# Mixture-of-experts stage of a two-layer decoder step: empty expert rows left out of the activation gather and of the result store

**Trace summary.** The page is one execution under the profiler, slowest core; times in us unless marked ns, Lnnn a source line. Parts: engine busy times, 40 slices in busy tenths (PEclk is TensorE's granted clock), DMA queues, the critical chain, the costliest instruction groups (busy, mean ns, idle before and its releaser), DMA issues. The chain is left out here.

```text
span 2631.2 us, 34092 instructions
## 1 busy us (share of the span) xinstructions
PE 2201.7 (84%) x12473; PEld 1521.3 (58%) x12473; DVE 1328.7 (50%) x2481; ACT 1136.9 (43%) x2224; POOL 212.6 (8%) x280
## 2 busy tenths in 40 slices
PE   5899998999988969947985598688899998859871
PEld 4677776888876846843332488644356665633320
DVE  4766666666646984441111722467745656431115
ACT  5687877778752215320000422145555555200102
POOL 1111100111100000000001000000022220000001
PEclk9999999999998879968998698779999999969986
DMA  7744544445441624088998632100087774479995
GB/s 241 262 190 181 211 164 196 196 187 204 175 133 43 82 89 174 8 358 357 424 423 346 248 123 78 41 1 1 1 338 271 286 254 172 179 290 426 423 426 185
DMA packets 111000, 551.70 MB, mean 210 GB/s; under 512 B 35632, under 2 KB 43824, under 8 KB 75888
## 3 DMA queue, kind: packets, MB, share of 16 engines
q1 hardware_dynamic: 74592, 298.01, 30.3%
q0 software_dynamic: 25952, 228.60, 22.5%
q10 hardware_dynamic: 10320, 23.26, 2.4%
HBM read 506.93 MB, written 46.97 MB: 211 GB/s over the span
## 5 line engine op out<-in xcount | busy, mean ns | idle before, releaser
L1918 ACT COPY cc_rows<-cc_bank 64x512 f32<-64x512 f32 x512 | 297.9, 582 | 167.0 <-PE cc_bank L1823 133.1
L1886 PE MATMUL cc_bank<-cc_hi,cc_w_hi 128*128 128x512 f32 x768 | 330.9, 431 | 4.7 <-ACT cc_hid L1936 4.7
L1886 PE MATMUL cc_bank<-cc_hi,cc_w_lo 128*128 128x512 f32 x768 | 305.8, 398 | 0.0
L1375 PE MATMUL moe_bank<-arena 128*64 128x512 f32 x1024 | 239.7, 622 | 28.8 <-DMA arena<-in_moe_w_gate_up 25.9
L1823 PE MATMUL cc_bank<-all_ident,cc_raw 128*128 128x128 f32 x1024 | 158.7, 279 | 45.2 <-DMA cc_raw<-in_cache_cmp_kv,cc_idx 27.2
L1375 PEld LDWEIGHTS moe_bank<-arena 128*64 128x64 f32 x1024 | 84.6, 144 | 178.8 <-issue 145.1
L1823 PEld LDWEIGHTS cc_bank<-all_ident,cc_raw 128*128 128x128 f32 x1024 | 129.2, 143 | 84.9 <-issue 54.6
L1886 PEld LDWEIGHTS cc_bank<-cc_hi,cc_w_lo 128*128 128x128 f32 x768 | 146.3, 190 | 34.6
L1886 PEld LDWEIGHTS cc_bank<-cc_hi,cc_w_hi 128*128 128x128 f32 x768 | 147.1, 192 | 32.5 <-issue 12.0
L1886 PE MATMUL cc_bank<-cc_lo_a,cc_w_hi 128*128 128x512 f32 x384 | 151.9, 396 | 0.0
L1886 PE MATMUL cc_bank<-cc_lo_b,cc_w_hi 128*128 128x512 f32 x384 | 151.4, 394 | 0.0
(11 more groups left out here) (498 smaller groups left out, 4415.7 us busy)
## 6 DMA issues: line engine op xcount, KB each, us to landing
arena<-in_moe_w_gate_up SPq DMA_DIRECT2D x64, 2048.0 KB, 29.6
arena<-in_moe_w_down SPq DMA_DIRECT2D x64, 1024.0 KB, 31.0
y_rows<-arena ACTq DMA_DIRECT2D x32, 512.0 KB, 9.9
arena<-in_cache_win_kv SPq DMA_DIRECT2D x8, 1024.0 KB
out_s_win<-in_cache_win_kv SPq DMA_DIRECT2D x8, 1008.0 KB
arena<-in_kv_w SPq DMA_DIRECT2D x3, 2048.0 KB, 11.3
y_rows<-cc_hid SPq DMA_DIRECT2D x1, 4352.0 KB, 48.7
arena<-in_b_w_qg SPq DMA_DIRECT2D x1, 4288.0 KB, 24.0
```

What stands on the lines that cost most here:

```text
L1375: ins = pe.matmul(BG[q][r, :], xgT[:, k, r], weights.gate_up[j % RING][e][:, k, :], start=(k == 0), stop=(k == KT - 1))
L1886: ins = pe.matmul(BM[n][:, :], w[:, var, sp_, P * m:P * m + P], (lo[r] if x is lo else x[:, r])[:, var, :, :], start=(sp_ == 0 and i == 0) ...
L1918: ins = nc.scalar.copy(dst, src)
```

**Starting point.**

| what | value |
|---|---|
| median of 3 runs | 2636.73 us |
| profiled execution, its time | 2633.0 us |
| its span | 2631.2 us |
| mean granted TensorE clock | 0.907 |
| PE / DVE / ACT / POOL busy | 84% / 50% / 43% / 8% of the span |
| HBM read, written | 506.93 MB, 46.97 MB |

**Computes.**

```python
def hier_moe(x, w_group, w_expert, w_gate_up, w_down):
    ...                                   # T = 576 tokens, D_MODEL = 1024
    g_top, g_sel = lax.top_k(lg, 1)       # one of 4 groups
    e_top, e_loc = lax.top_k(le_g, TOP_K_IN_GROUP)   # 2 of the 8 experts in it
    w = g_w[:, None] * jax.nn.softmax(e_top, axis=-1)
    e_id = g_sel * EXPERTS_PER_GROUP + e_loc
    n_asg = T * TOP_K_IN_GROUP            # 1152 assignments
    ...                                   # sorted by expert, padded to blocks
    def expert_block(args):
        e, toks = args
        gate, up = jnp.split(xt[toks] @ w_gate_up[e], 2, axis=-1)   # 1024 x (2*256)
        return (jax.nn.silu(gate) * up) @ w_down[e]                 # 256 x 1024
    ...
    out = jnp.zeros((T, shp[-1]), x.dtype).at[row_tok].add(
        yb.reshape(n_rows, shp[-1]) * row_w[:, None].astype(x.dtype))
```

**Modification.**

`route` writes two lists in place of one: for the gather, the token of each row, or 1024 where there is none; for the store, the row's number in `y_rows`, or 4096 and more where there is none. Both transfers are now indirect and have a bounds check that skips such rows. GpSimd issues the store as a scatter, after the gather of the pair two ahead. Since rows are no longer all written, `glu` first fills 2048 rows of `y_rows` from `x_prompt`, HBM to HBM, once, on SyncE's queue.

```diff
@@ glu
+                for q in range(NE * RB // SEQ):
+                    sp.dma_start(y_rows[SEQ * q:SEQ * q + SEQ, :], A["x_prompt"][0]).then_inc(rows_filled, 16)
                 norm.store(sp, lambda i, t0, n: [x_dram[t0:t0 + n, :]], range(4))
...
+                sp.wait_ge(rows_filled, 16 * (NE * RB // SEQ))
@@ route
-                pool.iota(tok, pattern=[[P, NT]], base=0, channel_multiplier=1,
+                pool.iota(tok, pattern=[[-P, NT]], base=NO_TOKEN, channel_multiplier=-1,
...
+                pool.iota(iy, pattern=[[P, NPAIR]], base=0, channel_multiplier=1,
...
-                v.tensor_copy(rt, bank[0][:, 0:NPAIR])
-                v.tensor_copy(rt_more[:, 0:NMORE:2], bank[0][0:RB, NPAIR:NPAIR + (NMORE + 1) // 2])
-                link(v.tensor_copy(rt_more[:, 1:NMORE:2], bank[0][RB:P, NPAIR:NPAIR + NMORE // 2]))
+                v.tensor_scalar(rt, bank[0][:, 0:NPAIR], -1.0, float(NO_TOKEN), ALU.mult, ALU.add)
+                v.tensor_scalar(yrf, bank[0][:, 0:NPAIR], 0.0, float(NO_ROW), ALU.is_equal, ALU.mult)
+                v.tensor_scalar(mf[:, 0:NMORE:2], bank[0][0:RB, NPAIR:NPAIR + (NMORE + 1) // 2], -1.0, float(NO_TOKEN), ALU.mult, ALU.add)
+                link(v.tensor_scalar(mf[:, 1:NMORE:2], bank[0][RB:P, NPAIR:NPAIR + NMORE // 2], -1.0, float(NO_TOKEN), ALU.mult, ALU.add))
+                link(v.tensor_tensor(yrow, yrf, iy, ALU.add))
+                link(v.tensor_scalar(rt_more, mf, float(TOK - 1), None, ALU.min))
@@ experts
                     pool.indirect_dma_start(out=xg, out_offset=None, in_=x_dram,
-                                            in_offset=bass.IndirectOffsetOnAxis(ap=idx[q][:, 0:1], axis=0)).then_inc(x_in, 16)
-                pairs(pool, gather)
+                                            in_offset=bass.IndirectOffsetOnAxis(ap=idx[q][:, 0:1], axis=0),
+                                            bounds_check=TOK - 1, oob_is_err=False).then_inc(x_in, 16)
+
+                def scatter(j):
+                    after(pool, y_out, 16 * j)
+                    pool.tensor_copy(yidx[j % 2][:, 0:1], yrow[:, j:j + 1]).then_inc(yidx_ready, 1)
+                    pool.wait_ge(yidx_ready, j + 1)
+                    pool.wait_ge(y0_ready, j + 1)
+                    pool.wait_ge(y1_ready, j + 1)
+                    pool.indirect_dma_start(out=y_rows, out_offset=bass.IndirectOffsetOnAxis(ap=yidx[j % 2][:, 0:1], axis=0), in_=y,
+                                            in_offset=None, bounds_check=P * NPAIR - 1, oob_is_err=False).then_inc(y_out, 16)
+
+                gather(0, 0)
+                gather(0, 1)
+                for j in range(NPAIR):
+                    if j + 2 < NPAIR:
+                        gather((j + 2) // 2, j % 2)
+                    scatter(j)
+                pool.wait_ge(y_out, 16 * NPAIR)
...
                     nc.scalar.copy(y[:, 512:D], BY[1][:, :]).then_inc(y1_ready, 1)
-                    act.wait_ge(y0_ready, j + 1)
-                    act.wait_ge(y1_ready, j + 1)
-                    act.dma_start(y_rows[P * j:P * j + P, :], y).then_inc(y_out, 16)
...
-                act.wait_ge(y_out, 16 * NPAIR)
```

More of the change, by code:

```diff
@@ L830, in move_logits, with glu @@
             self.nc.scalar.copy(lgT[:, a:b], self.logit_bank[j][0:NG + NE, 0:b - a]).then_inc(self.lg_moved, 1)
-def glu(nc, A, R, x, ident, w_in, x_in, weights, x_dram):
+def glu(nc, A, R, x, ident, w_in, x_in, weights, x_dram, y_rows):
     with Scope(nc, "glu") as s:
@@ L850, in glu @@
         JOBS = 2 + 4 * NB
-        last_stored = s.sem("last_stored")
+        last_stored, rows_filled = s.sem("last_stored"), s.sem("rows_filled")
         router, lgT = R(22784, KT, NG + NE), R(LGT_OFF, TOK, np_=NG + NE)
@@ L1055 @@
 LGT1_OFF = 46720
+NO_TOKEN = 1024
+YROW_OFF = 72
+NO_ROW = 4096
 BIG = 1e30
@@ L1092, in route @@
         in_col = place(NT, 2, NCOL)
+        mf = place(NMORE, np_=RB)
+        yrf, iy = place(NPAIR), place(NPAIR)
+        yrow = T(YROW_OFF, NPAIR, dt=I32)
         lgT = R(lgt_off, TOK, np_=NG + NE)
@@ L1131, in _ @@
                           allow_small_or_imprecise_dtypes=True).then_inc(made, 1)
+                pool.iota(iy, pattern=[[P, NPAIR]], base=0, channel_multiplier=1,
+                          allow_small_or_imprecise_dtypes=True).then_inc(made, 1)
                 pool.memset(ones, 1.0).then_inc(made, 1)
@@ L1135, in _ @@
                 pool.memset(le, 0.0).then_inc(made, 1)
-                pool.wait_ge(made, 11)
+                pool.wait_ge(made, 12)
                 pool.affine_select(out=tri, in_=ones, compare_op=ALU.is_gt, fill=0.0, base=0,
@@ L1146, in _ @@
                 pe.wait_ge(ohs, 1)
-                pe.wait_ge(made, 12)
+                pe.wait_ge(made, 13)
                 for i in range(NT):
@@ L1173, in first_largest @@
                     link(v.tensor_tensor(one, idx, bc(low.unsqueeze(2), [P, NT, n]), ALU.is_equal))
-                v.wait_ge(made, 11)
+                v.wait_ge(made, 12)
                 v.wait_ge(logit, 1)
@@ L1308, in experts @@
         xg, xgT, y = place(D), place(KT, P), place(D)
-        idx = [place(2, dt=I32) for _ in range(2)]
+        assert D <= NT * 2 * P
+        idx, yidx = ([place(2, dt=I32) for _ in range(2)] for _ in range(2))
+        yrow = T(YROW_OFF, NPAIR, dt=I32)
+        yidx_ready = s.sem("yidx_ready")
         h, sg = place(DE), place(DE)
@@ L3496, in build @@
             if layer == 0:
-                glu(nc, A, R, x, ident, glu_in, x_in, weights, x_dram)
+                glu(nc, A, R, x, ident, glu_in, x_in, weights, x_dram, y_rows)
             else:
```

**Effect.** Change in run time: -0.5%.

The kernel after takes 2622.26 us, the median of 7 runs (2619.84 to 2628.5), against 2637.09 us before (7 runs on the same chips). The ratio is 0.995 with a 95% interval of 0.9938 to 0.9961: faster by 0.5%, about 13 to 15 us, half of what was forecast.

What follows compares the result with a forecast made beforehand. The prediction took the DMA engines to bound both expert stages. It counted 28 us gained, 14 us a layer, less about 2 us of added costs, so 26 us: 2610 us, range 2595 to 2630.

Steps and rivals of the forecast that it cites:

- The limit: Both expert stages: DMA engines limit, busy the whole time at 424 to 426 GB/s; TensorE busy 39 to 47 of 50 us.
- TensorE's waits alone: Layer 0 expert stage: TensorE waits 34.4 us for activations and weights, room for 17 us less DMA time a layer.
- 28 us were counted: Expert stages: gain from empty rows left out of gather and store, 14 us a layer, 28 us in all.
- the division of bytes by the total rate of 424 GB/s: Expert stages: 7.3 MB a layer left out, at 424 GB/s, is 17 us of DMA time a layer.
- The price of the new way: Routing, scatter issue and landing, fill: added costs, about 2 us taken off the 28 us gain.
- The last scatter of each layer may land a microsecond or so later: End of each layer's expert stage: the last scatter lands possibly a microsecond or so later.
- What was said to be free: Fill should hide, at most a few microseconds; single buffers free in time; routing steps estimated at 0.5 us a layer.
- The fill: In `glu`: writes 8.4 MB and reads as much, some 40 us, hidden in a 50 us stretch with DMA engines empty.
- The three more steps in the routing: Each routing: three small dependent VectorE steps added, an estimate of 0.5 us a layer.
- One buffer each for `xg` and `y`: Expert stages: store 9.8 us, gather 11.1 us to land, against a pair's roughly 14 us; buffers free in time.
- The rival: Expert stages: pairs wait 2 us for `y` or `xg`, fill delays first weights 15 us; about 2665 us; slower chance 0.08.

**Why the prediction was wrong: half the gain.**

**The limit was right.** In what follows the stage of a layer runs from TensorE's first turn of gathered rows to the last copy of a result, and its end from there to the first gather of `combine`, which reads the results back. The forecast said that the DMA engines limit the expert stages and that leaving out the empty rows, 44% of them, takes 7.3 MB a layer out of a saturated stream. The queues' bytes confirm it (14.7 MB in both layers), in mid-stage the stream stays at 422 to 424 GB/s, and with all rows put back on the new path the kernel took 2645.83 us against 2622.26 us with them left out. The main cause of the measured gain is this: fewer bytes ahead of the weights. The two expert stages became 21.6 us shorter, 476.2 to 454.6 us. The forecast looked for this in TensorE's waits alone; they fell by 12.8 us, and the other 8.7 us are products that ran faster.

**The size of that gain was too large: 28 us were counted, 21.6 us came (22 to 24 us against the kernel with all rows put back).** The step that failed is the division of bytes by the total rate of 424 GB/s, as if the 16 DMA engines shared what was left out. A transfer of 128 rows puts eight fixed rows on each engine (the trace fits 4c to 4c+3 and 32+4c to 32+4c+3 of each block of 64), tokens fill each block from row 0, and a load of weights has landed only when its slowest engine is done: with the rows crowded TensorE waited 5.4 us for its last weights, with a good part of the engines idle. By the experts' token counts the fullest engine sheds 24 and 35 of its 128 rows in the two layers, the mean engine 56. Spreading the rows evenly, with the same bytes, shortened the stages by another 4 to 7 us and the kernel to 2615.41 us; crowding them on few engines made it 2653.62 us, slower than before the change, with all the bytes still left out. Over both layers the fullest engine sheds 0 of its 256 rows when they are crowded, 59 in natural order and about 97 when spread. At 0.16 us a row in each of the two directions, an estimate from these counts makes the stages 0, 19 and 31 us shorter than with no row left out; they were 1.3 us longer, 23.4 us shorter and 27.5 or 30.2 us shorter (two versions). The Trainium skill states this placing of partitions on engines (page "DMA: Bandwidth & Descriptors", section "The descriptor swizzle"), and the trace agrees.

**The price of the new way was set at 2 us and is about 9 us.** With no row left out the kernel took 9 to 10 us more than before (ratio 1.0033). The step that failed is "The last scatter of each layer may land a microsecond or so later". GpSimd issues it 1.5 us after the last copy starts, not 0.7 us, spends 1.0 us on it, and `combine` starts 9.9 us after that issue began; with the direct store it started 6.5 us after the issue. The two ends grew by 6.6 us, and with only the last store of each layer made direct again the kernel took 2615.63 us. The Trainium skill says of the direct path's descriptor generator that its setup is faster (the same page, section "SWDGE vs HWDGE vs iDMA"); these 3.4 us agree in direction, though no run here separates setup from landing.

**What was said to be free was free.** The fill was over ahead of an empty stretch and routing started 0.2 us later than before. The three more steps in the routing hardly show: they put off the first gather by 0.6 us in layer 0 and 0.2 us in layer 1, and from the routing's first copy to the first turn of `xg` it takes 42.3 and 37.7 us, 42.4 and 37.5 us before. One buffer each for `xg` and `y` cost no more than before: scatters landed after 10.6 us in the median, and a copy into `y` was released last by a scatter once a layer, after 4.0 us where 3.8 us are usual. TensorE did wait for `x` ten more times after the first gather in layer 0, 7.1 us in all, but before the change it was 10.4 us in six waits. The rival, scatter and gather in each other's way on one queue with a late fill, did not come true; stages with all rows on the new path were 1.8 us longer in sum.

**The sum.** 28 us counted for the stages, less 6.4 us, most of it uneven engines, less 6.6 us at the ends, is 15.0 us. The medians give 14.8 us, but the ratio gives 13 us and the two profiled executions 12.4 us, so that the sum meets the medians this closely is in part luck: 2.6 us were lost outside stages and ends, in a part that takes 902 to 905 us from kernel to kernel without any of these edits touching it. Gathering alone gave 10 us of it (2627.01 us); the scatter, with as many bytes saved, added only some 3 to 5 us.

Crowding gives the check from the other side: the fullest engine then moves as many full rows as with no row left out, and the stages took as long, 479.3 and 478.0 us; the kernel was 8 us slower than that one because sixteen small steps that make its lists took 3.3 us a layer. What stays open: why natural order brought 23.4 us in the stages where the fullest engine's rows give 19, a difference near the 3.6 us by which the stages of two kernels with the same placing differed. Whether the spread placing and the direct last store add up was not tried.

**What to carry to other kernels.**

When a transfer limits a stage, count the bytes of its fullest DMA engine, not the total: ragged rows that fill a tile from one side leave their empty slots on a few engines. Deal consecutive rows out over the engines through the index lists, in an idle wait of the engine that makes them. And keep the last transfer ahead of a barrier on the path that lands soonest, even if it moves more bytes: a whole direct store of 512 KB let the next block start 3.4 us sooner after its issue than a scatter of fewer rows.

**What the runs showed of the hardware.**

- A row that the bounds check skips is not free of a packet: it leaves one of 4 bytes that takes 9 ns, against 0.16 us for a row of 4 KB.
- The same bytes in the same transfers took 2615.41, 2622.26 or 2653.62 us by which partition holds which row; 6.6 us of the last are steps that make its lists.
- Weights that were all issued by 1388 us kept TensorE waiting until 1420 us where one placing of the rows had left some DMA engines more to do than others, with the mean busy share of the engines at 0.4 to 0.8 during its last wait.
- With fewer waits TensorE's products took less time: 8.7 us less over the two stages. Ahead of the last pair of layer 0 the kernel before waited 4.4 us for weights; its 32 products then took 9.4 us, where the last pair after, behind a wait of 1.1 us, took 7.1 us:

```profile
1414.17 9.44 PE L1375 MATMUL moe_bank<-arena 128*64 128x512 f32 x32 [4.37 <-DMA arena<-in_moe_w_gate_up]
```

```profile
1406.37 7.09 PE L1409 MATMUL moe_bank<-arena 128*64 128x512 f32 x32 [1.08 <-DMA arena<-in_moe_w_gate_up]
```

The granted clock from 1410 to 1420 us was 0.66 before, between the levels of 1.2 and 2.4 GHz, and 1.00, that is 2.4 GHz, after:

```profile
1410.00:1420.00 10.00, 5.83 (x16) 1.76 (x18) 0.53 (x1) 0.42 (x1) 0.00 (x0) 0.66 0.99 411
```

```profile
1410.00:1420.00 10.00, 7.59 (x36) 2.44 (x30) 1.11 (x2) 1.34 (x3) 0.18 (x1) 1.00 0.39 147
```

Not every pair gained. In the kernel after, the pair ahead of the last one, behind a wait of 3.2 us, took 10.0 us for the same 32 products, and the granted clock was 0.72 from 1390 to 1400 us.
